# Three pairs of gate blocks by seven half products in the second mixer, with the attention units over ten blocks

**Profile.** The page is one execution under the profiler, slowest core; times in us unless marked ns, Lnnn a source line. Parts: engine busy times, 40 slices in busy tenths (PEclk is TensorE's granted clock), DMA queues, the critical chain, the costliest instruction groups (busy, mean ns, idle before and its releaser), DMA issues.

```text
span 2446.2 us, 29794 instructions
## 1 busy us (share of the span) xinstructions
PE 2411.3 (99%) x11510; PEld 1920.4 (79%) x11510; DVE 1735.8 (71%) x2088; ACT 1074.3 (44%) x1549; POOL 141.4 (6%) x230
## 2 busy tenths in 40 slices
PE   8999999999999999999999999999999999999997
PEld 6877666688888888888788777788878888888885
DVE  7668766646877778798863565455588777786888
ACT  7245777625333333333642333343456333334336
POOL 1002100000000010000001000000001000100001
PEclk9999999999999999999999999999999999999999
DMA  5110000132533382500133122234344433715103
GB/s 209 53 56 23 1 1 13 66 129 104 172 104 104 113 300 95 180 1 18 61 128 121 55 70 69 70 138 148 133 150 173 171 104 112 264 38 200 41 1 138
DMA packets 76231, 252.24 MB, mean 103 GB/s; under 512 B 6304, under 2 KB 6352, under 8 KB 76064
## 3 DMA queue, kind: packets, MB, share of 16 engines
q1 hardware_dynamic: 43728, 131.08, 16.6%
q0 software_dynamic: 32368, 119.32, 13.0%
HBM read 186.78 MB, written 62.91 MB: 102 GB/s over the span
## 4 chain that ended last, share of the span: by engine, by line
PE 87%; DVE 8%; ACT 2%; issue 2%; DMA 0%; DVEq 0%; ACTq 0%; SPq 0%; PEldq 0%
PE ps L2952 27%; PE ps L3385 20%; PE ps L3423 18%; PE ps L3553 7%; PE ps L3026 3%; PE ps L3256 2%; PE ps L3318 1%; DVE opQ_lo L2367 1%; DVE opQ_lo L2364 1%; PE ps L3298 1%; DVE spot L2409 1%; DVE ql_raw L2404 1%; PE ps L3480 1%; PE ps L3499 1%; PE ps L3220 1%
## 5 line engine op out<-in xcount | busy, mean ns | idle before, releaser
L3423 PE MATMUL ps<-opQ_hi 128*128 128x512 f32 x896 | 350.3, 391 | 2.8 <-DVE opQ_lo L2367 2.8
L3423 PE MATMUL ps<-opQ_lo,opQ_hi 128*128 128x512 f32 x896 | 348.7, 389 | 0.0
L3423 PE MATMUL ps<-opQ_hi,opQ_lo 128*128 128x512 f32 x896 | 348.7, 389 | 0.0
L3423 PEld LDWEIGHTS ps<-opQ_hi 128*128 128x128 f32 x896 | 168.2, 188 | 42.2 <-DVE opQ_lo L2367 7.2
L3423 PEld LDWEIGHTS ps<-opQ_hi,opQ_lo 128*128 128x128 f32 x896 | 168.2, 188 | 35.1
L3423 PEld LDWEIGHTS ps<-opQ_lo,opQ_hi 128*128 128x128 f32 x896 | 168.2, 188 | 34.6 <-issue 0.2
L1385 ACT ACTIVATE opQ_hi<-spot 128x1024 fp32r<-128x1024 f32 x80 | 84.9, 1061 | 235.8 <-PE ps L3423 196.7
L3385 PE MATMUL ps<-opQ_hi,form_hi 128*128 128x512 f32 x416 | 161.8, 389 | 0.0
L3385 PE MATMUL ps<-opQ_lo,form_hi 128*128 128x512 f32 x416 | 161.8, 389 | 0.0
L3385 PE MATMUL ps<-opQ_hi,form_lo 128*128 128x512 f32 x416 | 161.8, 389 | 0.0
L2952 PE MATMUL ps<-opP_hi,w_hi 128*128 128x512 f32 x510 | 159.5, 394 | 2.3 <-DVE T L2651 0.7
(11 more groups left out here) (508 smaller groups left out, 4964.7 us busy)
## 6 DMA issues: line engine op xcount, KB each, us to landing
w_stage<-in_w_stream SPq DMA_DIRECT2D x96, 512.0 KB, 3.6
h_spill<-T POOLq DMA_DIRECT2D x56, 512.0 KB, 5.0
pair_raw<-in_w_stream SPq DMA_DIRECT2D x26, 1024.0 KB, 5.8
spot<-in_w_stream SPq DMA_DIRECT2D x24, 1024.0 KB, 7.2
spot<-h_spill POOLq DMA_DIRECT2D x24, 1024.0 KB, 9.3
qh_raw<-in_w_stream SPq DMA_DIRECT2D x8, 1024.0 KB, 11.6
ql_raw<-h_spill POOLq DMA_DIRECT2D x8, 1024.0 KB, 7.7
g_spill<-T POOLq DMA_DIRECT2D x16, 512.0 KB, 2.9
```

What stands on the lines that cost most here:

```text
L3423: mm = pe.matmul(ps[:, down_bank(sc, f) + m, :], weight, operand, start=(g == 0 and kt == 0 and weight is wh and operand is hi), stop=(g = ...
```

**Old kernel.**

- time, median of three: 2448.07 us
- the profiled execution's own time: 2448.01 us
- its span: 2446.2 us
- TensorE busy: 2411.3 us, 99% of the span
- VectorE busy: 1735.8 us, 71%
- ScalarE busy: 1074.3 us, 44%
- share of TensorE in the chain that ended last: 87%
- granted TensorE clock, mean: 0.997 of full speed
- DMA, mean: 103 GB/s

**Reference program.**

```python
for l in range(DEPTH):
    h = _rmsnorm(x, g_mix_pre[l])
    proj = jnp.einsum('bsd,de->bse', h, w_in[l]) + b_in[l]
    u_pool, q, k, v, gates = jnp.split(proj, IN_SPLITS_2, axis=-1)
    y_pool = _multiscale_pool(u_pool, w_pool[l], pool_scale[l])      # windows 2, 4, 8, 16
    q = _partial_rotary(q.reshape(B, S, N_Q_HEADS, HEAD_DIM), cos, sin)
    k = _partial_rotary(k.reshape(B, S, N_KV_HEADS, HEAD_DIM), cos, sin)
    v = v.reshape(B, S, N_KV_HEADS, HEAD_DIM)
    y_attn = _sliding_window_sink_attention(
        q.reshape(B, S, N_KV_HEADS, GROUP, HEAD_DIM), k, v, attn_sinks[l])
    g = jax.nn.sigmoid(gates.astype(jnp.float32)).astype(x.dtype)
    g_pool, g_attn = g[..., :D_MODEL], g[..., D_MODEL:]
    merged = (g_pool * jnp.einsum('bsc,cd->bsd', y_pool, w_branch_pool[l])
              + g_attn * jnp.einsum('bsc,cd->bsd', y_attn, w_branch_attn[l]))
```

**Patch.** Three pairs of gate blocks (the first six of sixteen) are taken out of the stream of plain blocks and computed as seven half products each, by Strassen's scheme. They stand after the sixth plain block: 20 plain blocks are left, six ahead of the pairs and fourteen behind. The operand's four sums are made from the normed input by VectorE and ScalarE in the blocks ahead of the pairs. The swap of rotary rows, whose buffer lies where operands of the pairs lie, is started when the pairs' last product is done. The sixteen attention units and the collecting turn stand in blocks 8 to 18, one or two to a block; query rotation is done in two halves, and the pool sums in fourteen parts that stand inside the units. In a unit's turn the scores now stand ahead of the transposes of the unit before.

```diff
 
 
-B_PP, B_WIN, B_WOUT, B_UP1, B_GATE, B_WIN2, B_MIXG, B_WO2 = 0, 2, 10, 18, 22, 30, 40, 64
-B_WO2B, B_UPA, B_UPB, B_END = 72, 80, 88, 96
+B_PP, B_WIN, B_WOUT, B_UP1, B_GATE, B_WIN2, B_MIXG, B_WO2 = 0, 2, 10, 18, 22, 30, 40, 58
+B_WO2B, B_UPA, B_UPB, B_END = 66, 74, 82, 90
 UP_END = (B_GATE, B_END)
 R_WIN, R_WOUT, R_UP, R_GATE, R_WO2 = 2, 18, (26, 140), 90, 132
 IN_PLAIN, IN_PAIRS = 4, 4
 B_WINR = B_WIN + IN_PLAIN
 IN_SUMS = [(k, i) for k in range(3) for i in range(3)] + [(k, 3) for k in range(3)] + [(3, i) for i in range(4)]
-B_BR, R_WIN2, R_MRG = 56, 98, 108
+B_BR, R_WIN2, R_MRG = 50, 98, 108
 QKV_FIRST = (4, 5, 6, 7, 8, 9, 0, 1, 2, 3)
 UNITS = 2 * WIN
-POOL_AT = (9, 11, 13, 15)
 FF_PLAIN, FF_PAIRS = (4, 8), (14, 12)
+MIX_PLAIN, MIX_PAIRS = 6, 3
+MIX_BLOCKS = 26 - 2 * MIX_PAIRS
+UNITS_AT = {8: (0,), 9: (1,), 10: (2, 3), 11: (4, 5), 12: (6,), 13: (7, 8), 14: (9,), 15: (10, 11), 16: (12, 13), 17: (14, 15), 18: (16,)}
+POOL_PARTS = [(gi, i) for gi in range(4) for i in range(gi + 2)]
+POOL_AT = {1: 1, 2: 1, 3: 1, 4: 1, 5: 1, 6: 1, 7: 2, 8: 2, 9: 2, 10: 2}
 
 O_PP, O_WIN, O_WOUT, O_UP1, O_GATE, O_WIN2, O_Y, O_WO2 = 0, 2, 10, 18, 26, 34, 42, 50
...
+            def win2_in(i):
                 load(B_WIN2 + i, None, None, i % 2, B_WIN2 + i - (R_WIN2 + QKV_FIRST[i]))
-            for i in range(16):
-                load(B_MIXG + i, None, None, i % 2, B_MIXG + i - (R_MRG + 3 * (i // 2) + i % 2))
+
+            def gate_pair_in(p):
+                if p >= 2:
+                    sp.wait_ge(ff["lo"], in_low_no(1, 7 * (p - 2) + 6))
+                elif in_turned(p):
+                    sp.wait_ge(x_upd, DT)
+                else:
+                    sp.wait_ge(w_lo_done, B_WIN2 + MIX_PLAIN)
+                row = (R_MRG + 3 * p) * P
+                sp.dma_start((T if in_turned(p) else w_stage)[:, :, :], t["w_stream"][row:row + 2 * P, :].rearrange("(a p) n -> p a n", p=P))\
+                  .then_inc(y_stored if in_turned(p) else p_landed, 16)
+
+            win2_in(0)
+            win2_in(1)
+            gate_pair_in((MIX_PAIRS - 1) % 2)
+            for i in range(2, MIX_PLAIN):
+                win2_in(i)
+            gate_pair_in(MIX_PAIRS % 2)
+            for p in range(2, MIX_PAIRS):
+                gate_pair_in(p)
+            sp.wait_ge(ff["lo"], in_low_no(1, 7 * (MIX_PAIRS - 2) + 6))
+            for i in range(MIX_PLAIN, 10):
+                win2_in(i)
+            for i in range(16 - 2 * MIX_PAIRS):
+                g_ = 2 * MIX_PAIRS + i
+                load(B_MIXG + i, None, None, i % 2, B_MIXG + i - (R_MRG + 3 * (g_ // 2) + g_ % 2))
...
-            pool.wait_ge(mm_done, B_WIN2)
+            def gate_pair_out(p, slot):
+                pool.wait_ge(ff["relu"], in_scaled_no(1, p, slot))
+                pair_spilled(pool, slot, p - 1)
+                pool.dma_start(g_spill[(2 * p + slot) * P:(2 * p + slot + 1) * P, :], in_tiles(1, p)[slot]).then_inc(kept[slot], 16)
+
+            for p in range(MIX_PAIRS):
+                for slot in range(2):
+                    if p < MIX_PAIRS - 1 or slot == 0:
+                        gate_pair_out(p, slot)
+            pool.wait_ge(ff["mm"], MM0[1] + 7 * MIX_PAIRS)
+            pool.memset(swq[:, :, :], 0.0).then_inc(s["zero"], 1)
+            pool.wait_ge(s["zero"], 1)
+            pool.wait_ge(s["z"], 4)
+            for a in (0, 64):
+                for u, v in ((a, a + 8), (a + 8, a)):
+                    pool.dma_start(swq[u:u + 8, :, :], Z2[v:v + 8, 4:8, :]).then_inc(s["swap"], 16)
             pool.dma_start(tabC[:, :], t["tabC"]).then_inc(s["consts"], 16)
             pool.dma_start(tabS[:, :], t["tabS"]).then_inc(s["consts"], 16)
-            pool.dma_start(icnt[:, :, :], t["icnt"]).then_inc(s["consts"], 16)
-            pool.dma_start(wpool[:, :, :], t["w_pool"]).then_inc(s["consts"], 16)
+            for slot in range(2):
+                pair_spilled(pool, slot, MIX_PAIRS - 2)
+            pool.memset(swk[:, :], 0.0).then_inc(s["zero"], 1)
+            pool.wait_ge(s["zero"], 2)
+            pool.wait_ge(s["z"], 5)
+            pool.wait_ge(s["swap"], 64)
+            for a in (0, 64):
+                for u, v in ((a, a + 8), (a + 8, a)):
+                    pool.dma_start(swk[u:u + 8, :], Z2[v:v + 8, 8, :]).then_inc(s["swap"], 16)
+            gate_pair_out(MIX_PAIRS - 1, 1)
+            pool.memset(kpad[:, 0:P], 0.0).then_inc(s["zero"], 1)
+            pool.wait_ge(s["consts"], 32)
             pool.wait_ge(r_done, 4)
             pool.dma_start(mask2[:, :, :], t["mask2"]).then_inc(s["consts"], 16)
-            pool.wait_ge(s["spill"], 16 * DT + 16)
-            pool.memset(kpad[:, 0:P], 0.0).then_inc(s["zero"], 1)
+            pool.dma_start(icnt[:, :, :], t["icnt"]).then_inc(s["consts"], 16)
+            for slot in range(2):
+                pair_spilled(pool, slot, MIX_PAIRS - 1)
             pool.memset(vpad[:, 0, :], 0.0).then_inc(s["zero"], 1)
-            pool.memset(swk[:, :], 0.0).then_inc(s["zero"], 1)
-
-            pool.memset(swq[:, :, :], 0.0).then_inc(s["zero"], 1)
-            pool.wait_ge(s["zero"], 4)
-            for z, sw, tiles in ((4, swq[:, :, :], slice(4, 8)), (5, swk[:, :].unsqueeze(1), slice(8, 9))):
-                pool.wait_ge(s["z"], z)
-                if z == 5:
-                    pool.wait_ge(s["swap"], 64)
-                for a in (0, 64):
-                    for u, v in ((a, a + 8), (a + 8, a)):
-                        pool.dma_start(sw[u:u + 8], Z2[v:v + 8, tiles, :]).then_inc(s["swap"], 16)
-            for g_ in range(16):
-                pool.wait_ge(evac_done, B_MIXG + g_ + 1)
-                if g_ >= 2:
-                    pool.wait_ge(kept[g_ % 2], 16 * (g_ // 2))
+            pool.dma_start(wpool[:, :, :], t["w_pool"]).then_inc(s["consts"], 16)
+            for g_ in range(2 * MIX_PAIRS, 16):
+                pool.wait_ge(evac_done, B_MIXG + g_ - 2 * MIX_PAIRS + 1)
+                pool.wait_ge(kept[g_ % 2], 16 * (g_ // 2))
                 pool.dma_start(g_spill[g_ * P:(g_ + 1) * P, :], T[:, g_ % 2, :]).then_inc(kept[g_ % 2], 16)
 
             pool.wait_ge(mm_done, B_WO2)
...
-            for d in range(26):
-                b, u = B_WIN2 + d, d - 8
-                if d:
+            for d in range(MIX_BLOCKS):
+                b, units = B_WIN2 + d, UNITS_AT.get(d, ())
+                if d and d != MIX_PLAIN - 1:
+                    if d == MIX_PLAIN:
+                        act.wait_ge(ff["mm"], MM0[1] + 7 * MIX_PAIRS)
                     next_high(b, b // 2, d % 2)
-                if 1 <= u <= UNITS:
-                    turned_out(u - 1)
-                if 0 <= u < UNITS:
-                    weights(u)
-                if d < 10:
+                if d == 1:
+                    for k in range(4):
+                        in_scaled(1, k)
+                elif d in (2, 3):
+                    in_sum_high(1, IN_SUMS[8 * (d - 2):8 * (d - 1)])
+                elif d == MIX_PLAIN - 1:
+                    for f in range(3):
+                        in_high(1, f)
+                for u in units:
+                    if u:
+                        turned_out(u - 1)
+                    if u < UNITS:
+                        weights(u)
+                    if d < 10 and u == units[-1]:
+                        qkv_bias(d)
+                    if u:
+                        attended(u - 1)
+                    if 0 <= u - 5 < 8:
+                        pooled_out(u - 5)
+                if d < 10 and not units:
                     qkv_bias(d)
+                if d == MIX_PLAIN - 1:
+                    in_pairs(1)
+                    act.wait_ge(ff["mm"], MM0[1] + 7 * MIX_PAIRS - (4 if MIX_PAIRS == 3 else 3))
+                    w_high(b + 1, (b + 1) // 2, 0)
                 if d == 7:
                     for w in range(2):
                         act.wait_ge(s["vtr"], w + 1)
                         if w == 0:
-                            act.wait_ge(s["zero"], 2)
-                        act.activation(vpad[:, 1 + 4 * w:5 + 4 * w, :].rearrange("p a b -> p (a b)"), ps[:, 4 + w, :], ACT.Copy)                           .then_inc(s["vtc"], 1)
-                if 1 <= u <= UNITS:
-                    attended(u - 1)
-                    if 0 <= u - 5 < 8:
-                        pooled_out(u - 5)
-                if d in (22, 23):
-                    split_y(2 * (d - 22))
-                    split_y(2 * (d - 22) + 1)
+                            act.wait_ge(s["zero"], 4)
+                        act.activation(vpad[:, 1 + 4 * w:5 + 4 * w, :].rearrange("p a b -> p (a b)"), ps[:, 4 + w, :], ACT.Copy)\
+                           .then_inc(s["vtc"], 1)
+                if d in (MIX_BLOCKS - 4, MIX_BLOCKS - 3):
+                    split_y(2 * (d - MIX_BLOCKS + 4))
+                    split_y(2 * (d - MIX_BLOCKS + 4) + 1)
...
-            def pooled(gi):
-
-                width = POOL_W[gi]
-                v.wait_ge(s["z"], 7 + gi)
+            def pool_part(gi, i):
+
```

(286 more changed lines are left out.)

274 lines of the change are left out of this document (126 added, 148 removed).

**Predicted.** TensorE was taken to bound the second mixer; 8.2 us off for left-out half products and about 9 us of waits on gave 2449 us, no measurable change, 8 times in 10 between 2442 and 2454.

**Effect.** New time over old: 1.0029, so close to no change.

The changed kernel takes 2455.70 us (median of 8 runs, 2455.08 to 2456.92), the kernel before 2448.44 us beside it; the ratio is 1.0029, 95% interval 1.0018 to 1.004. The change costs 7.3 us, more than the forecast's range allowed. The profiled execution took 2455.08 us, its span is 2453.4 us.

The account below looks back on a forecast made before the run.

Parts of the forecast that it names:

- 8.2 us saved: Second mixer on TensorE: three pairs leave out three half products of 2.72 us each, minus 8.2 us.
- about 9 us of new waits: TensorE behind the pairs: waits before block eight and for scores of units 0, 1 and 2 sum to about 9 us.
- serial start behind the pairs: Clearing to block eight's weights takes some 26 us against TensorE's 23 us of work: a wait of about 3 us.
- the start of the rotation: Behind the pairs' last product: clearing 3.54 us, then about 11 us from the four DMAs' issue to VectorE's first rotation.
- the scores of unit 0: First scores on TensorE: held 1 to 2 us by the bias and value copies of block seven.
- Unit 1's wait for the second half of the rotation: Unit 1's scores: held about 2 us by the rotation's second half, 4.6 us behind unit 0.
- Unit 2's for unit 0's output copy: Unit 2's scores: held 2 to 3 us by unit 0's output copy, standing behind unit 1 and a copy-out.
- The double blocks: Later blocks with two units: safe, as VectorE needs 16.4 us against 17.8 us or more on TensorE.
- a way to the other side: Behind the pairs: swap lands sooner, rotation's halves fit under block seven, half the waits fall away, about 2443 us.

**Why the prediction was wrong.**

The forecast was 2449 us, no measurable change, from 8.2 us saved and about 9 us of new waits; measured were 2455.7 us, 7.3 us over the kernel before. The largest wait was of the kind forecast and far too small, and two terms were missing. Blocks are counted from 0, the pairs left out; block eight is the first with an attention unit inside.

**The main cause** is the serial start behind the pairs. The rotary swap's buffer lies on an operand of the pairs, and the changed kernel clears and fills it only after the pairs' last product. From there clearing, swap, tables, half a rotation, a copy-out, a bias and the split of block eight's weights follow one another, and TensorE runs out of work for 7.54 us. With the clearing and the swap moved ahead by five products, to the last product that reads the buffer, the kernel took 2445.66 us: 10.0 us less, and 0.11% less than the kernel before instead of 0.3% more. The two tables were issued 5.0 us earlier in that run too, because GpSimd no longer cleared ahead of them, and took 7.4 instead of 12.6 us. With the rotation started 2.3 us later, by fetching the tables only after the swap, the wait grew by 2.35 us and the time by 3.05 us, to 2458.75 us.

**The saving held.** Three half products at 2.72 us, 8.2 us, was forecast. TensorE's busy time in the mixer fell from 422.98 to 414.49 us, 8.5 us, once the low clock was out of the way (the kernel with the earlier swap and the earlier output copy, 2443.45 us).

**The step that failed: the start of the rotation.** The forecast took 3.54 us for clearing and 11 us for the swap, as in the kernel before, and set block eight's wait to 3 us. From the last product to the rotation it was 14.5 us by that count and 19.3 us in the trace, so the wait was 7.54 us. Of the 4.8 us missed, 2.2 are the tables, which landed after the swap and were left out of the sum; their buffer too is an operand of the pairs' last product, so they could not be there earlier. 2.0 are the swap: its last transfer landed 13.0 us after the first issue, with 1 MB of tables in flight beside it, and 11.0 us after it in the kernel before. With the tables held back it took 11.5 us, so about 1.5 of the 2.0 are the tables' doing. The other 0.5 us is spent ahead of the clearing and between clearing and swap. In the kernel before TensorE waited for neither swap nor tables. The steps behind the start, half a rotation in 7 us and 4.6 us from copy-out to low part, and TensorE's 23 us of work, came out as forecast.

The trace shows the order, though no run changed it: the operand's sums write over the input, so they wait until its 4 MB have been written out (17.6 us), and VectorE's 16 sums then delay that block's low part.

**Smaller terms.** The forecast let the scores of unit 0 wait 1 to 2 us. They did not, because TensorE came late itself; with work put into the idle time they waited 1.25 us. Unit 1's wait for the second half of the rotation was 0.56 us and not 2. Unit 2's for unit 0's output copy was 2.41 us, as forecast (2 to 3). All waits together were 11.9 us and not 9, with 3.7 us of low clock on top.

**The double blocks kept up, though the sum behind it was not the whole of it.** The forecast set 16.4 us of VectorE's work for two units against 17.8 us on TensorE. From unit 2's scores on TensorE never idles in the changed kernel. But with unit 0's copy ordered earlier, unit 3 waited 1.4 us, because VectorE stood idle for 2.17 us for the next weights' high part before it took up unit 2: the order of its work decided, which a sum of it does not show. The earlier output copy alone gave 1.6 us (2454.14 us) where 3.9 were expected.

The forecast named a way to the other side: a swap that lands sooner and a rotation that fits under block seven, half of the waits gone, 2443 us. The earlier swap makes that: 4.4 us of waits are left of 11.9, and the kernel takes 2445.66 us.

**What to carry to other kernels.**

When work is moved ahead of a stage, ask which buffers it shares with what that stage must prepare, and write down the whole series from the last reader of each buffer to the first consumer: clearing, every transfer, tables too, and each copy that stands behind them in an engine's order. Take transfer times from a place with as much in flight as the new one will have. Then wait for the last product that reads the buffer, not for the last product of the stage: five products of slack were worth 10 us here, more than the 8.2 us that the three left-out products saved.

**What the runs showed of the hardware.**

The granted clock fell to its lower level behind idle times of 7.54 us (window means 0.63 and 0.70) and of 9.89 us, and stayed low for 5.0 and 6.1 us of work. Behind 2.41 us of idle time (unit 2's scores) it fell too, for about 3.3 us of work; there the clock was 1.00 through the idle time and fell 0.7 us after TensorE had taken up work again. With 5.4 us of transposes in the first idle time, 2.32 us stayed idle before block eight, and the clock stayed at 1.00; so idle times of nearly the same length went either way. The Trainium skill, page "TensorE: Matmul & The Clock Gate", section "What's actually happening", describes two levels, chosen by how busy the engine has been recently; the traces agree on the two levels (matmuls 0.43 us apart at the lower, 0.23 at the upper).

That this low clock need not cost anything was not expected: kept up by the added transposes, the clock sped block eight's first half from 7.83 to 5.74 us, and the kernel took 2454.92 us against 2455.70, within the spread of the runs, and the mixer's stretch (its second block to the first output product) 430.22 us against 430.33. TensorE reached the next wait sooner and waited longer, since VectorE was late. A low clock behind a wait is worth counting only where TensorE itself sets the time next.

Transfers in flight slowed one another. The swap is four transfers of 8 partitions and 128 KB each. The last landed 13.0 us after the first issue beside the two tables of 512 KB, 11.5 us after it with the tables held back, and 9.7 us after it where it was issued five products earlier. The second table took 12.6 us from issue to landing beside the swap and 5.1 us behind it.
